# A transformer kernel: a program of its own for the first seam, one queue for its transfers, and a shared last half

**Trace summary.** The page is one execution under the profiler, slowest core; times in us unless marked ns, Lnnn a source line. Parts: engine busy times, 40 slices in busy tenths (PEclk is TensorE's granted clock), DMA queues, the critical chain, the costliest instruction groups (busy, mean ns, idle before and its releaser), DMA issues.

```text
span 2038.1 us, 37430 instructions
## 1 busy us (share of the span) xinstructions
PE 2019.3 (99%) x15108; PEld 1931.6 (95%) x15108; DVE 693.0 (34%) x1078; ACT 748.1 (37%) x1209; POOL 1012.7 (50%) x1280
## 2 busy tenths in 40 slices
PE   8999999999999999999999999999999999999998
PEld 8999999999889999999999999999998998888887
DVE  4222210388656322220062222103885462222102
ACT  5222222355555322222252222223555463222321
POOL 6544454485315544454374444544753155454541
PEclk9999999999999999999999999999999999999999
DMA  4322332122211322232122223321222113223321
GB/s 154 114 84 91 104 104 92 58 94 80 71 32 42 104 93 82 93 114 99 56 84 93 87 88 104 108 88 58 94 83 69 32 52 105 102 93 104 114 71 42
DMA packets 48272, 174.86 MB, mean 86 GB/s; under 512 B 5168, under 2 KB 9392, under 8 KB 48176
## 3 DMA queue, kind: packets, MB, share of 16 engines
q1 hardware_dynamic: 45792, 170.97, 25.6%
q10 hardware_dynamic: 2384, 2.52, 0.4%
HBM read 171.38 MB, written 2.10 MB: 85 GB/s over the span
## 4 chain that ended last, share of the span: by engine, by line
PE 97%; DVE 2%; ACT 1%; DMA 1%; issue 0%; ACTq 0%; DVEq 0%
PE ps L1447 95%; PE ps L1776 1%; DMA h<-in_x 1%; DVE h L1109 0%; DVE xl L1114 0%; DVE tmp L1103 0%; DVE osb L1394 0%; DVE tmp L1142 0%; ACT whi L707 0%; DVE xl L1404 0%; PE ps L1655 0%; ACT xh L731 0%; DVE probT L1362 0%; ACT prob L977 0%; DVE small L1371 0%
## 5 line engine op out<-in xcount | busy, mean ns | idle before, releaser
L644 POOL TENSOR_TENSOR wlo<-raw,whi 128x256 fp32r<-128x256 f32 (+2 forms) x1160 | 919.9, 825 | 771.7 <-ACT whi L707 771.6
L1447 PE MATMUL ps<-xh,whi 128*128 128x264 f32 (+2 forms) x3000 | 708.2, 299 | 4.6 <-POOL wlo L644 1.9
L1447 PE MATMUL ps<-xl,whi 128*128 128x264 f32 (+2 forms) x3000 | 704.6, 298 | 0.0
L1447 PE MATMUL ps<-xh,wlo 128*128 128x264 f32 (+2 forms) x3000 | 703.3, 297 | 0.0
L1447 PEld LDWEIGHTS ps<-xh,whi 128*128 128x128 f32 x3000 | 490.5, 189 | 23.1 <-DVE xl L1114 3.1
L1447 PEld LDWEIGHTS ps<-xl,whi 128*128 128x128 f32 x3000 | 489.3, 189 | 14.9
L1447 PEld LDWEIGHTS ps<-xh,wlo 128*128 128x128 f32 x3000 | 489.0, 189 | 13.7
L707 ACT ACTIVATE whi<-raw 128x1024 fp32r<-128x1024 f32 (+1 forms) x290 | 322.5, 1113 | 153.3 <-PE ps L1447 153.0
L1447 PE MATMUL ps<-hidh,whi 128*128 128x264 f32 (+2 forms) x1276 | 313.8, 296 | 0.0
L1447 PE MATMUL ps<-hidl,whi 128*128 128x264 f32 (+2 forms) x1276 | 312.7, 296 | 0.0
L1447 PE MATMUL ps<-hidh,wlo 128*128 128x264 f32 (+2 forms) x1276 | 312.6, 295 | 0.0
(11 more groups left out here) (184 smaller groups left out, 1632.6 us busy)
## 6 DMA issues: line engine op xcount, KB each, us to landing
raw<-in_ffn_gate SPq DMA_DIRECT2D x88, 512.0 KB, 3.5
raw<-in_ffn_up SPq DMA_DIRECT2D x88, 512.0 KB, 3.5
raw<-in_ffn_down SPq DMA_DIRECT2D x64, 704.0 KB, 4.0
raw<-in_w_in SPq DMA_DIRECT2D x28, 512.0 KB, 3.5
raw<-in_w_out SPq DMA_DIRECT2D x16, 512.0 KB, 3.5
raw<-in_w_q SPq DMA_DIRECT2D x8, 384.0 KB, 3.3
out_t<-h SPq DMA_DIRECT2D x16, 128.0 KB, 1.7
h<-in_x ACTq DMA_DIRECT2D x2, 528.0 KB, 8.2
```

The lines of the kernel that those rows point to most:

```text
L644: ins = nc.gpsimd.tensor_tensor(w_lo(n)[:, at], raw[:, r, at], w_hi(n)[:, at].bitcast(F32), ALU.subtract)
L1447: return nc.tensor.matmul(o, w, x, start=start, stop=stop)
```

**Old kernel.**

| what | value |
|---|---|
| median of 3 runs | 2040.71 us (2039.69 to 2041.12) |
| the profiled execution | 2039.9 us, span 2038.1 us |
| busy: TensorE | 2019.3 us (99%) |
| busy: GpSimd, ScalarE, VectorE | 1012.7, 748.1, 693.0 us |
| the warm-up, 72 matmuls | 1.87 to 7.48 us |
| TensorE in 8.00 to 11.00 | busy 1.40 us, clock 1.00 |
| TensorE in 11.00 to 13.80 | busy 1.13 us, clock 0.63 |
| TensorE in 13.80 to 17.00 | busy 3.20 us, clock 0.50 |
| TensorE in 17.00 to 20.00 | busy 3.00 us, clock 0.74 |
| moved in 2.20 to 5.00, 5.00 to 8.00, 8.00 to 11.00 | 289, 403, 401 GB/s |
| starts of two matmuls of one tile | 0.22 us apart at clock 0.50, 0.12 at 1.00 |
| four parts of `wlo` on GpSimd | 2.97 to 3.21 us |
| 528 columns of float32 on VectorE (L1160) | 0.70 us |

**Reference program.**

```python
def rms_norm(x, g):
    xf = x.astype(jnp.float32)
    y = xf * lax.rsqrt(jnp.mean(xf * xf, axis=-1, keepdims=True) + EPS)
    return (y * g.astype(jnp.float32)).astype(x.dtype)

def swiglu(u, w_gate, w_up, w_down):
    return (jax.nn.silu(u @ w_gate) * (u @ w_up)) @ w_down

...
    h = jnp.concatenate([meta, x], axis=1)
    for l in range(DEPTH):
        f = swiglu(rms_norm(h, ffn1_pre_g[l]), ffn1_w_gate[l], ffn1_w_up[l], ffn1_w_down[l])
        h = h + 0.5 * rms_norm(f, ffn1_post_g[l])
        z = rms_norm(h, mix_pre_g[l]) @ w_in[l]
...
        h = h + rms_norm(y, mix_post_g[l])
        f = swiglu(rms_norm(h, ffn2_pre_g[l]), ffn2_w_gate[l], ffn2_w_up[l], ffn2_w_down[l])
        h = h + 0.5 * rms_norm(f, ffn2_post_g[l])
    return h[:, N_META:]
```

**Patch.** Block 0 gets a seam program of its own on ScalarE, VectorE, GpSimd and SyncE. All large transfers go into SyncE's queue: half of the first weight tile, token chunks 0 to 3, its other half, chunks 4 to 7, the next two tiles, the second half's tokens, the fourth tile, the constants. VectorE makes the low parts of the first three tiles (the first in two halves) and adds the squares; GpSimd makes only the fourth. ScalarE does all highs of the first half before any square. The warm-up has 48 matmuls instead of 72. In the last half of the last seam `step` writes a buffer of its own, and GpSimd does the additions of chunks 1, 3 and 5. In `stat_out` the wait for the last square stands between its two matmuls instead of ahead of both.

```diff
-WARM_UP = 72
+WARM_UP = 48
+FIRST = DC // 2 * P
+POOL_TAIL = (1, 3, 5)
+DVE_TAIL = (0, 2, 4, 6, 7)
...
+        tail_step = sb_at("tail_step", xh_at, [P, DC, T], F32)
...
+            def first_loads():
...
+                g, u = a["ffn1_gate"][0], a["ffn1_up"][0]
+                sp.dma_start(raw[:, 0, 0:FIRST], g[0, :, 0:FIRST]).then_inc(first_in, 16)
+                tokens(0)
+                sp.dma_start(raw[:, 0, FIRST:DC * P], g[0, :, FIRST:DC * P]).then_inc(raw_full[0], 16)
+                tokens(1)
+                load(1, u[0])
+                load(2, g[1])
+                tokens(2)
+                load(3, u[1])
+                sp.dma_start(consts[:, :], a["consts"]).then_inc(consts_in, 16)
...
-                seam(b)
+                if b == 0:
+                    pool.wait_ge(lo_ready, lo_made(RING - 2))
+                    lo(RING - 1)
+                else:
+                    seam(b)
                 lo_run(slot0[b] + RING, slot0[b + 1] if b + 1 < NB else NSLOT)
+            for i, k in enumerate(POOL_TAIL):
+                pool.wait_ge(step_ready, seam_n(NB - 1, 1, k))
+                hk = half(h[:, k, :], True, 1)
+                nc.gpsimd.tensor_tensor(hk, hk, half(tail_step[:, k, :], True, 1), ALU.add).then_inc(pool_tail, 1)
...
             act.dma_start(par[:, :, :], a["params"]).then_inc(par_in, 16)
-            for i, (s, k0, nk) in enumerate(H_PARTS):
-                act.dma_start(h[:, k0:k0 + nk, s * HALF:(s + 1) * HALF],
-                              a["x"][k0:k0 + nk, :, s * HALF:(s + 1) * HALF].rearrange("k p t -> p k t"))\
-                    .then_inc(h_in[i], 16)
-                if i == 0:
-                    act.dma_start(consts[:, :], a["consts"]).then_inc(consts_in, 16)
...
+            def first_seam():
...
+                first_high(0)
+                operand_half(0, 0, 0, "high")
+                operand_half(0, 1, 0, "high")
+                first_high(1)
+                for k in range(2, DC):
+                    operand_half(0, k, 0, "high")
+                hi(1)
+                hi(2)
+                for k in range(4):
+                    operand_half(0, k, 0, "square")
+                for k in range(4, DC):
+                    operand_half(0, k - 4, 1, "high")
+                    operand_half(0, k, 0, "square")
+                hi(3)
+                for k in range(4, DC):
+                    operand_half(0, k, 1, "high")
+                    operand_half(0, k - 4, 1, "square")
+                for k in range(4, DC):
+                    operand_half(0, k, 1, "square")
+                rs_pre_half(0, 0)
+                hi(RING)
+                rs_pre_half(0, 1)
+                tables(SILU_TABLES)
...
+                def tail():
+                    for k in range(DC + 1):
+                        if k < DC:
+                            nc.vector.tensor_tensor(half(tail_step[:, k, :], trim, 1), half(f(b - 1, k), trim, 1),
+                                                    bank(U[b, "post"], trim, 1), ALU.mult).then_inc(step_ready, 1)
+                        if k - 1 in DVE_TAIL:
+                            dve.wait_ge(step_ready, seam_n(b - 1, 1, k - 1))
+                            hk = half(h[:, k - 1, :], trim, 1)
+                            nc.vector.tensor_tensor(hk, hk, half(tail_step[:, k - 1, :], trim, 1), ALU.add)\
+                                .then_inc(dve_tail, 1)
...
+            def first_seam():
...
+                low(0, 0)
+                operand_lo(0, 0)
+                operand_lo(1, 0)
+                low(0, 1)
+                for k in range(2, DC):
+                    operand_lo(k, 0)
+                low(1, None)
+                low(2, None)
+                for k in range(1, DC):
+                    add(k, 0)
+                    if k >= 4:
+                        operand_lo(k - 4, 1)
+                for k in range(4, DC):
+                    operand_lo(k, 1)
+                    if k > 4:
+                        add(k - 4, 1)
+                for k in range(4, DC):
+                    add(k, 1)
...
-                    slot_in(n + q)
+                    if b == q == 0:
+                        pe.wait_ge(first_lo, 1)
+                    else:
+                        slot_in(n + q)
                     unit_free(u + q)
                     for k in range(DC):
+                        if b == q == 0 and k == DC // 2:
+                            slot_in(n)
...
-                stat_in(b, 0)
+                if b > 0:
+                    stat_in(b, 0)
                 for k in range(DC - 2):
+                    if b == 0 and k == DC // 2:
+                        stat_in(0, 0)
...
-            def half_sum(u, trim, s, srcs, done):
+            def half_sum(u, trim, s, srcs, done, last=None):
                 for i, src in enumerate(srcs):
+                    if last is not None and i == len(srcs) - 1:
+                        pe.wait_ge(sq_ready, last)
...
-                pe.wait_ge(sq_ready, sq_n(b, DC - 1, s))
                 if s == 0:
                     unit_free(U[b + 1, "post"])
-                half_sum(U[b + 1, "post"], trimmed(b), s, [tmp[4], tmp[(DC - 1) % 2]], stat_post)
+                half_sum(U[b + 1, "post"], trimmed(b), s, [tmp[4], tmp[(DC - 1) % 2]], stat_post,
+                         sq_n(b, DC - 1, s))
```

More of the change, by code:

```diff
@@ L432, in build_program @@
         h_in = [sem(f"h_in{i}") for i in range(len(H_PARTS))]
+        first_in = sem("first_in")
+        first_hi = sem("first_hi")
+        first_lo = sem("first_lo")
         rope0_in = sem("rope0_in")
@@ L516, in build_program @@
         yah_ready = sem("yah_ready")
+        pool_tail = sem("pool_tail")
+        dve_tail = sem("dve_tail")
         out_done = sem("out_done")
@@ L588, in load, with tokens @@
                 sp.dma_start(raw[:, n % RING, 0:k], src).then_inc(raw_full[n % RING], 16)
+            def first_loads():
+                def tokens(i):
+                    s, k0, nk = H_PARTS[i]
+                    sp.dma_start(h[:, k0:k0 + nk, s * HALF:(s + 1) * HALF],
+                                 a["x"][k0:k0 + nk, :, s * HALF:(s + 1) * HALF].rearrange("k p t -> p k t"))\
+                        .then_inc(h_in[i], 16)
+                g, u = a["ffn1_gate"][0], a["ffn1_up"][0]
[8 more added lines that the diff above has]
+                sp.dma_start(consts[:, :], a["consts"]).then_inc(consts_in, 16)
             for b in range(NB):
@@ L618, in _ @@
                     name = "ffn1" if b % 3 == 0 else "ffn2"
-                    with sp.Fori(0, FC // 2) as j:
+                    if b == 0:
+                        first_loads()
+                    with sp.Fori(1 if b == 0 else 0, FC // 2) as j:
                         for m in range(2):
@@ L629, in _ @@
                 for k in range(DC):
-                    sp.wait_ge(h_ready, seam_n(NB - 1, s, k))
+                    if s == 0:
+                        sp.wait_ge(h_ready, seam_n(NB - 1, s, k))
+                    elif k in POOL_TAIL:
+                        sp.wait_ge(pool_tail, POOL_TAIL.index(k) + 1)
+                    else:
+                        sp.wait_ge(dve_tail, DVE_TAIL.index(k) + 1)
                     sp.dma_start(out[k][:, s * (SEQ // 2):(s + 1) * (SEQ // 2)], half(h[:, k, :], True, s))\
@@ L719, in rms_ln_half, with operand_half, high_half @@
                                             bias=eps)
-            def operand_half(b, k, s):
+            def operand_half(b, k, s, only=None):
                 l, trim = b // 3, b > 0 and trimmed(b - 1)
                 g = ("ffn1_pre_g", "mix_pre_g", "ffn2_pre_g")[b % 3]
+                if only != "square":
+                    high_half(b, k, s, l, trim, g)
+                if only != "high":
+                    square_half(b, k, s, trim)
+            def high_half(b, k, s, l, trim, g):
                 if b == 0:
@@ L732, in operand_half, with square_half @@
                                      scale=col(g, l, k)).then_inc(xh_ready, 1)
+            def square_half(b, k, s, trim):
                 ring = SQUARES[s]
@@ L817, in seam, with first_high @@
                     tables(EXP_TANH_TABLES if b % 3 == 1 else SILU_TABLES)
+            def first_seam():
+                def first_high(q):
+                    if q == 0:
+                        act.wait_ge(first_in, 16)
+                    else:
+                        act.wait_ge(raw_full[0], 16)
+                    at = slice(q * FIRST, (q + 1) * FIRST)
+                    nc.scalar.activation(whi[:, 0, at], raw[:, 0, at], ACT.Copy)\
+                        .then_inc(hi_ready if q else first_hi, 1)
+                first_high(0)
[21 more added lines that the diff above has]
+                tables(SILU_TABLES)
             tables(LN_EXP_TABLES)
@@ L1040, in _ @@
             for b in range(NB):
-                seam(b)
+                first_seam() if b == 0 else seam(b)
                 if b % 3 == 1:
@@ L1120, in seam @@
```

(25 more changed lines are left out.)

**Effect.** About level: a run takes 0.49% less time than it did.

2030.60 us median of 5 runs (2030.29 to 2030.87) against 2040.71 us before (5 runs as well): 0.9951 of the time before, 95% interval 0.9937 to 0.9966. 10.1 us came off where 6.1 were forecast; the forecast range (2031.8 to 2037.8) lies above the result. The profiled executions have spans of 2038.1 and 2028.5 us, 9.6 us apart.

A forecast was written before the change was run, and what follows sets the result against it. The prediction took TensorE to bound the kernel, busy for 2019.3 of 2038.1 us. From 2040.7 us it took 5.0 for the opening and 1.1 for the tail, giving 2034.6 us, range 2031.8 to 2037.8.

The forecast's parts named there:

- the opening: Start of the kernel: second product starts at 11.1 us where it started at 17.3; 5.0 us taken off.
- the moved wait of the statistic: Last half's statistic: its first product runs ahead of the last square, worth 0.45 us, counted within the tail.
- the tail: End of the kernel: three additions leave VectorE, 1.05 us less 0.4 for interference, plus 0.45 for the statistic; together 1.1 us.
- The late tokens and the engine sequence: Opening: one queue lands token chunks 4 to 7 near 7.0 us; last operand at 10.0, VectorE's whole-tile subtraction done at 11.1.
- The clock: TensorE in the opening: gain 6.8 us without a half-clock dip, 4.2 with one of the same length; 5.0 taken.
- GpSimd's interference: VectorE beside GpSimd: an xl chunk takes 0.49 us with GpSimd quiet; in the tail interference takes 0.4 of 1.05 us.
- The other side: Opening: VectorE becomes the bottleneck, TensorE starves at half clock, opening ends near 39.6 us: 2048 us; slower by over 0.2%: 0.04.

**Why the prediction missed: the way was right, the size too small.**

The main cause of the measured gain is the opening, 5.8 of the 9.6 us between the two profiled spans, and it takes both parts of the change there. With the changed engine programs but the tokens in ScalarE's queue beside the weights, token chunk 4 was waited for until 12.49 us, the clock was half, and the kernel took 2035.83 us instead of 2030.60. With the transfers alone in the sequence of need on the old programs it took 2039.33 us against 2040.77, which is not clear of noise. Counted to the first reading of the first product, the opening's lead was 0.2 us with the programs alone, 0.7 with the transfers alone and 5.8 with both. Only together do they let the second product start at 11.96 us where it used to start at 17.3. Which of the new programs' parts matter was tested for one of them, VectorE's subtractions; the halved first tile and the later squares were not run apart.

Three terms of the prediction failed. It put the moved wait of the statistic at nothing between the blocks, where it was worth 1.6 us; it gave the tail 1.1 us, which measured 2.2; and it gave the opening 5.0, which measured 5.8.

- **The late tokens and the engine sequence.** The prediction said that the tokens share the DMA engines with weights needed later, and that the second product would start at about 11.1. The mechanism was right: tokens of chunks 0 to 3 were used from 5.6 us instead of 7.3, those of chunks 4 to 7 from 8.0 instead of 12.6, though the DMA engines moved hardly more in the same time (330 GB/s instead of 289 in 2.2 to 5 us, 388 instead of 403 in 5 to 8 us). The Trainium skill, DMA: Bandwidth & Descriptors, section Queues, rings and completion order, states that each DMA engine takes turns between the queues that have work for it. By that rule a second queue does not add rate but takes it from the first, and the trace agrees: with the tokens back in a second queue, chunk 4 came 4.5 us later (about 0.7 us of it is an estimate for the constants, which stood ahead of it again). The second product started 0.9 us later than said, and the path was not quite the one foreseen. Chunk 4 came at 8.0 instead of 7.0, but the last low part of the tokens was done at 10.2 instead of 10.0. VectorE then stood for 0.45 us until ScalarE had copied the second tile to its high part (0.96 us), which the prediction left out, and the whole-tile subtraction took 1.24 us instead of 1.1.
- **The clock.** This term was mis-sized. The prediction took 5.0 us, a weight between 6.8 without and 4.2 with a stretch at half clock. There was none (granted clock 1.00 throughout), and from 17.9, the old end with its clock loss, to 11.96 it is 5.9 us, measured as 5.8. Two misses partly cancelled there: the weight given to a dip that did not come took off 1.8 us, and the late second product took 0.9 of them back. So 5.0 came near 5.8 in part by luck. The prediction also told of the half clock as something that follows the wait for chunk 4. In the kernel before, matmuls were 0.22 us apart from 11.8 us on, before TensorE began to wait for that chunk at about 12.2. What made the clock fall is not shown.
- **The seams between the blocks.** This step is missing from the prediction: it gave the statistic's moved wait a value only behind the last product (0.45 us, measured 0.5). The same helper runs behind every block. Behind three of the first five, the feed-forward ones, the statistic's first matmul started 0.50 to 0.52 us behind the product's before it and now 0.12; behind the mixer blocks it is 0.12 either way. The lead grew by about 0.5 us at each of the three, 1.6 us in all, the largest miss. With the wait put back alone the kernel took 2032.52 us instead of 2030.60, and 1.5 of the 1.6 us were gone, with 0.5 at the end.
- **The tail.** The prediction took 1.05 us for three additions off VectorE and gave 0.4 back for GpSimd's interference. The stretch fell by 1.75 us. Sharing is worth 1.0 (5.4 us with all additions on VectorE, 4.4 shared). Another 0.75 came from what the prediction read past: before, a product waited for the addition just ahead of it, because two scratch buffers took turns, and cost 0.42 us; with a buffer for each chunk a product takes 0.33. With all eight additions on VectorE and the new buffer kept, the kernel took 2031.25 us.
- **GpSimd's interference.** In the opening it was there: the starts of two low parts of the tokens (`xl`) lay 0.42 us apart with GpSimd idle and 0.79 to 0.90 beside its work. The row of 0.49 us that the prediction took for a quiet one lay at 11.00, where GpSimd was busy until 11.16 and again from 11.12 (its times are rough); with GpSimd idle such a row is 0.48 to 0.49 all the same. In the tail there was none: VectorE's steps kept 0.33 us beside three GpSimd additions of 0.84. The Trainium skill, SBUF — State Buffer, section SBUF: two separate sides, states that the port which the two engines share is locked for a whole instruction, for VectorE when both its inputs lie in SBUF. The opening agrees with that, since `xl` reads two tiles of SBUF. In the tail every product has one input in PSUM. VectorE's additions have both in SBUF, but each started as GpSimd was idle or just ending: at 2022.42, with GpSimd's from 2022.59 to 2023.43, and at 2023.42. So the tail does not show what an addition started in the middle of GpSimd's would cost.
- **The other side.** That VectorE would become the bottleneck with three subtractions did not happen. With two of them on GpSimd instead the kernel took 2034.00 us, 3.4 more: 2.5 us lie between the spans of the traced executions, since TensorE waited for GpSimd's low parts until 13.81 and again until 17.36, and about 1 us is in the other executions alone, for a reason that stays open.

The misses of the terms, 0.8 + 1.6 + 1.1 = 3.5 us, are most of the 4.0 between forecast and result; the rest is the difference between the profiled spans and the medians.

**What to carry to other kernels.**

When an in-order engine waits for two things ahead of two instructions, put each wait in front of the instruction that needs it, and look at every place where the helper runs, not only the last: here three seams gave 1.6 us and the end 0.5. Put the opening's transfers into one queue in the sequence in which the engines' programs ask for them, and change both sides together, since either alone leaves the other's wait. Look for a product that waits for the addition just before it: here a buffer for each chunk was worth 0.75 us, and a second engine for three of the eight additions 1.0.

**What the runs showed of the hardware.**

- In the traces TensorE's clock did not follow the length of the wait just before it. With the low parts of two tiles on GpSimd the engine stood from about 10.9 to 13.8 us, and the granted clock stayed 1.00 in the profiled execution. With the tokens in ScalarE's queue it stood from 6.3 to 8.2 us, and matmuls were 0.22 us apart from 8.7 on. The first case is one execution, the fastest of six; the other five took about 1 us longer, and their clock was not traced.
- The granted clock of the profile can hide a slow stretch at the start. With 16 matmuls of warm-up it reads 1.00 in every stretch, yet the starts are 0.22 us apart until 10 us. The Trainium skill, TensorE: Matmul & The Clock Gate, section on the HAM clock gate, says that the throttled state is the default and activity releases it; the distances in that run agree, and the granted clock column does not show it.
- That slow stretch was free, because the first product waits for its operands: 2030.36 us with 16 matmuls of warm-up and 2030.60 with 48.
